# Token rows kept whole in DRAM between the experts of a decoder step, in place of quarter rows in partition order

**Profile.** The page is one execution under the profiler, slowest core; times in us unless marked ns, Lnnn a source line. Parts: engine busy times, 40 slices in busy tenths (PEclk is TensorE's granted clock), DMA queues, the critical chain, the costliest instruction groups (busy, mean ns, idle before and its releaser), DMA issues.

```text
span 1433.8 us, 35440 instructions
## 1 busy us (share of the span) xinstructions
PE 1399.6 (98%) x16073; PEld 847.8 (59%) x16073; DVE 434.1 (30%) x917; ACT 299.1 (21%) x551; POOL 208.3 (15%) x253
## 2 busy tenths in 40 slices
PE   7998999999999889999999999999999999999998
PEld 7885899999999564354354344344344344344345
DVE  7866656665597533110110110110110110110121
ACT  5445544343464543000000000000000000000000
POOL 4623230000065443200000000000000000000410
PEclk9999999999999989999999999999999999999999
DMA  9749795445664267999999999999999999999994
GB/s 323 252 137 299 253 327 197 159 121 155 217 208 168 97 237 288 362 418 420 417 418 420 417 419 419 407 419 419 407 419 419 409 416 418 407 419 419 401 407 186
DMA packets 162523, 470.31 MB, mean 328 GB/s; under 512 B 10304, under 2 KB 102848, under 8 KB 133440
## 3 DMA queue, kind: packets, MB, share of 16 engines
q1 hardware_dynamic: 154016, 438.56, 78.9%
q0 software_dynamic: 8352, 29.43, 5.7%
HBM read 450.26 MB, written 17.69 MB: 326 GB/s over the span
## 4 chain that ended last, share of the span: by engine, by line
PE 92%; DVE 2%; DMA 2%; SPq 1%; ACT 1%; issue 1%; POOL 0%; DVEq 0%; ACTq 0%
PE psum L1157 40%; PE psum L1197 20%; PE psum L333 9%; PE psum L334 8%; PE psum L335 8%; PE psum L867 1%; DMA keys_a<-in_cache_a_k 1%; DVE wlo L329 1%; PE psum L803 1%; SPq L411 1%; SPq L412 1%; ACT whi L325 1%; PE psum L733 0%; PE psum L852 0%; DMA raw<-in_cache_b_v 0%
## 5 line engine op out<-in xcount | busy, mean ns | idle before, releaser
L1157 PE MATMUL psum<-wexp,xg 128*32 128x512 f32 (+1 forms) x6144 | 579.2, 539 | 0.0
L1157 PEld LDWEIGHTS psum<-wexp,xg 128*32 128x32 f32 x6144 | 199.4, 110 | 374.8 <-issue 373.3
L1197 PE MATMUL psum<-wexp,act 128*32 128x256 f32 x5376 | 291.5, 379 | 0.0
L1968 DVE TENSOR_TENSOR am<-sg,psum 128x512 f32<-128x512 f32 (+1 forms) x48 | 26.9, 616 | 747.0 <-PE psum L1157 672.8
L1197 PEld LDWEIGHTS psum<-wexp,act 128*32 128x32 f32 x5376 | 174.7, 110 | 117.1 <-issue 3.1
L333 PE MATMUL psum<-hh,whi 128*128 128x288 f32 x696 | 207.5, 298 | 2.8 <-DVE wlo L329 2.8
L334 PE MATMUL psum<-hl,whi 128*128 128x288 f32 x696 | 205.3, 295 | 0.0
L335 PE MATMUL psum<-hh,wlo 128*128 128x288 f32 x696 | 205.1, 295 | 0.0
L329 DVE TENSOR_TENSOR wlo<-raw,whi 128x2048 fp32r<-128x2048 f32 (+1 forms) x66 | 144.8, 2194 | 49.0 <-ACT whi L325 49.0
L333 PEld LDWEIGHTS psum<-hh,whi 128*128 128x128 f32 x696 | 130.8, 188 | 11.8 <-issue 8.3
L713 POOL DMA_INDIRECT mixed<-o_rows,rowi x24 | 22.3, 927 | 761.4 <-DMA o_rows<-out_rows 754.4
(11 more groups left out here) (300 smaller groups left out, 1069.9 us busy)
## 6 DMA issues: line engine op xcount, KB each, us to landing
wexp<-in_w_moe SPq DMA_DIRECT2D x224, 1024.0 KB, 14.5
wexp<-in_w_moe SPq DMA_DIRECT2D x128, 768.0 KB, 13.5
raw<-in_w_gu_dense SPq DMA_DIRECT2D x22, 1024.0 KB, 5.2
wexp<-in_w_moe SPq DMA_DIRECT2D x32, 512.0 KB, 16.5
raw<-in_w_qkv_a SPq DMA_DIRECT2D x12, 1024.0 KB, 10.4
raw<-in_w_down_dense SPq DMA_DIRECT2D x16, 704.0 KB, 4.7
raw<-in_w_q_b SPq DMA_DIRECT2D x6, 1024.0 KB, 5.2
keys_a<-in_cache_a_k SPq DMA_DIRECT2D x20, 256.0 KB, 3.3
```

The costliest lines, as they stand in the source:

```text
L1157: ins = nc.tensor.matmul(ps[NG * part + r][32 * j:32 * j + 32, 0:wd], xg[:, r, 32 * k:32 * k + 32], wexp[:, q % RING, wd * j:wd * j + wd], ...
L1197: ins = nc.tensor.matmul(ps[6 + r // 2][32 * j:32 * j + 32, 256 * (r % 2):256 * (r % 2) + 256], act[:, r, 32 * kk:32 * kk + 32], wexp[:, q ...
L1968: V.tensor_tensor(am[:, r, 0:wd], sg[:, r, 0:wd], ps[NG + r][:, 0:wd], ALU.mult).then_inc(sem("gated_up"), 1)
```

**Old kernel.**

| what | value |
|---|---|
| time, median of 3 runs | 1435.73 us (1434.31 to 1440.35) |
| profiled execution, own time | 1435.59 us |
| its span in the trace | 1433.8 us |
| TensorE busy | 1399.6 us, 98% |
| VectorE (DVE) busy | 434.1 us, 30% |
| ScalarE (ACT) busy | 299.1 us, 21% |
| GpSimd (POOL) busy | 208.3 us, 15% |
| DMA, mean over the span | 328 GB/s |

**Computes.**

```python
def moe_ffn(x, w_router, w_gu, w_down):
    logits = jnp.einsum('nd,de->ne', x, w_router, preferred_element_type=jnp.float32)
    top_val, top_idx = lax.top_k(logits, TOP_K)
    gates = jax.nn.softmax(top_val, axis=-1).astype(x.dtype)
...
    def run_block(args):
        toks, e = args
        return swiglu(x_pad[toks], w_gu[e], w_down[e])
...
    return jnp.sum(out[dest_orig].reshape(n, TOP_K, d) * gates[..., None], axis=1)
...
h = rmsnorm(tok, norm_ffn[l])
f = moe_ffn(h, w_router[l // 2], w_gu_moe[l // 2], w_down_moe[l // 2])
tok = tok + f
```

**Change tried.** A block becomes 96 whole rows of 4 KB in DRAM. A token is scattered, and later gathered, as one row, by 6 indirect DMAs each way. The load of a block and the store of a result move 96 rows to or from 96 partitions, and the way between rows and the layout that TensorE wants (32 slots by 256 floats in each of 12 places) is made by 12 transposes on VectorE and by 12 copies on ScalarE per expert. The row numbers need fewer steps of arithmetic, and counts of semaphores follow.

```diff
         zeros = at("zeros", 92928, [P, NG, 256])
         am = at("am", 78848, [P, NG, 512])
         pm = at("pm", 86016, [P, 3, P])
-        xgs = at("xgs", 89088, [P, NG, 256])
+        xgs = at("xgs", 89088, [P, D])
+        out_toks = at("out_toks", 73728, [P, D])
         rw = sb("rw", [P, KD, NE])
         rwg = at("rwg", 96256, [P, KD, 32])
         ovw = at("ovw", 96256, [P, 256])
...
         sel = at("sel", 93696, [P, 12, 3 * NE])
         pslot = at("pslot", 94848, [P, 3, NE])
         gslot = at("gslot", 94944, [P, 3, NE])
-        rowf = at("rowf", 92160, [P, 4, 3, 4])
-        rowi = at("rowi", 92352, [P, 4, 3, 4], I32)
-        rowe = at("rowe", 92544, [P, 6])
+        rowf = at("rowf", 93184, [P, 4, 3])
+        rowi = at("rowi", 93312, [P, 4, 3], I32)
         mst = at("mst", 95264, [P, 3, 8])
         ovf = at("ovf", 95360, [P, 12, 2 * NE])
         tabf = at("tabf", 96128, [P, 16])
         tab = at("tab", 96192, [P, 16], I32)
-        h_rows = nc.dram_tensor("h_rows", (NBLK, P, NG, 256), F32, kind="Internal").ap()
-        o_rows = nc.dram_tensor("o_rows", (NBLK + 1, P, NG, 256), F32, kind="Internal").ap()
-        h_parts, o_parts = (x.rearrange("b p r d -> (b p r) d") for x in (h_rows, o_rows))
+        h_rows = nc.dram_tensor("h_rows", (NBLK, CAP, D), F32, kind="Internal").ap()
+        o_rows = nc.dram_tensor("o_rows", (NBLK + 1, CAP, D), F32, kind="Internal").ap()
+        h_flat, o_flat = (x.rearrange("b s d -> (b s) d") for x in (h_rows, o_rows))
+
+        def whole(rows, i):
+
+            return rows[i].rearrange("s d -> (s d)").rearrange("(p n) -> p n", p=P)
+
+        def block_rows(rows, n):
+
+            return rows[bass.ds(n, 1)].rearrange("b s d -> (b s) d")
+
         T_E, T_H, T_N = 0, OVER + 1, 2 * OVER + 2
         pgt = sb("pgt", [1, 2 * NSEQ], I32)
         qs = sb("qs", [P, 2])
...
                     expert_load(n, q, e if q < PER else e_next)
                     if q == RING + 2:
 
-                        eng.wait_ge(sem("out_copied"), 2 * n + 2)
-                        eng.dma_start(o_rows[bass.ds(n, 1)].rearrange("b p r d -> p (b r) d"), out_rows[:, :, :])\
+                        eng.wait_ge(sem("out_copied"), n + 1)
+                        eng.dma_start(block_rows(o_rows, n), out_toks[0:CAP, :])\
                             .then_inc(sem("last_stored" if last else "out_stored"), 16)
                     if q == 20 and not last:
 
-                        eng.wait_ge(sem("rows_moved"), 384)
+                        eng.wait_ge(sem("rows_moved"), 96)
                         eng.wait_ge(sem("xg_ready"), n + 1)
-                        eng.dma_start(xgs[:, :, :], h_rows[bass.ds(h_next, 1)].rearrange("b p r d -> p (b r) d")).then_inc(sem("xg_loaded"), 16)
+                        eng.dma_start(xgs[0:CAP, :], block_rows(h_rows, h_next)).then_inc(sem("xg_loaded"), 16)
 
 
             def entry(at, most):
...
             for c in range(3):
                 w = TB[c][1]
                 for i in range(2):
-                    for j in range(4):
-                        nc.gpsimd.indirect_dma_start(h_parts, bass.IndirectOffsetOnAxis(ap=rowi[0:w, i, c, j:j + 1], axis=0),
-                                                     htok[0:w, c, 256 * j:256 * j + 256], None).then_inc(sem("rows_moved"), 16)
-
-            eng.wait_ge(sem("rows_moved"), 384)
+                    nc.gpsimd.indirect_dma_start(h_flat, bass.IndirectOffsetOnAxis(ap=rowi[0:w, i, c:c + 1], axis=0),
+                                                 htok[0:w, c, :], None).then_inc(sem("rows_moved"), 16)
+
+            eng.wait_ge(sem("rows_moved"), 96)
             eng.wait_ge(sem("last_stored"), 16)
             for i in range(2):
                 for c, (t0, w) in enumerate(TB):
-                    for j in range(4):
-                        nc.gpsimd.indirect_dma_start(mixed[i][0:w, c, 256 * j:256 * j + 256], None, o_parts,
-                                                     bass.IndirectOffsetOnAxis(ap=rowi[0:w, 2 + i, c, j:j + 1], axis=0)).then_inc(sem("rows_moved"), 16)
+                    nc.gpsimd.indirect_dma_start(mixed[i][0:w, c, :], None, o_flat,
+                                                 bass.IndirectOffsetOnAxis(ap=rowi[0:w, 2 + i, c:c + 1], axis=0)).then_inc(sem("rows_moved"), 16)
             for b in "ab":
                 eng.wait_ge(sem(f"k_stored_{b}"), 32)
                 eng.wait_ge(sem(f"v_stored_{b}"), 32)
...
                 nc.scalar.activation(qs[:, 0:1], eps, ACT.Silu)
                 eng.wait_ge(pieces_used, PER * n + PRE)
                 eng.wait_ge(sem("out_stored"), 16 * n + 16)
-                for i in range(2):
-                    out_copy(i, "out_copied")
+                for r in range(NG):
+                    for j in range(4):
+                        row = slice(32 * j, 32 * j + 32)
+                        ins = nc.scalar.activation(out_toks[32 * r:32 * r + 32, 256 * j:256 * j + 256],
+                                                   ps[6 + r // 2][row, 256 * (r % 2):256 * (r % 2) + 256], ACT.Copy)
+                ins.then_inc(sem("out_copied"), 1)
                 for r in range(NG):
                     silu(0, r)
                 if last:
...
             starts = ov(2).rearrange("p (e b) -> p e b", b=2)[:, :, 0]
             V.scalar_tensor_tensor(out=ovf[:, 3, 0:NE], in0=starts, scalar=float(CAP), in1=con("extra"), op0=ALU.mult, op1=ALU.add)
             V.tensor_tensor(s3(10), pslot[:, :, :], con("row0").rearrange("p (c e) -> p c e", e=NE), ALU.add)
-            V.tensor_scalar(s3(7), pslot[:, :, :], 2 * CAP + 0.5, None, ALU.is_gt)
             chain(V.tensor_scalar(s3(8), pslot[:, :, :], CAP + 0.5, None, ALU.is_gt))
-            chain(V.scalar_tensor_tensor(out=s3(6), in0=s3(8), scalar=-float(CAP), in1=pslot[:, :, :], op0=ALU.mult, op1=ALU.add))
-            chain(V.scalar_tensor_tensor(out=s3(6), in0=s3(7), scalar=-float(CAP), in1=s3(6), op0=ALU.mult, op1=ALU.add))
-            V.tensor_scalar(s3(11), s3(6), 64.5, None, ALU.is_gt)
             chain(V.tensor_tensor(s3(8), s3(8), ovf[:, 3, 0:NE].unsqueeze(1).to_broadcast([P, 3, NE]), ALU.mult))
             chain(V.tensor_tensor(s3(10), s3(10), s3(8), ALU.add))
-            V.scalar_tensor_tensor(out=s3(11), in0=s3(6), scalar=32.5, in1=s3(11), op0=ALU.is_gt, op1=ALU.add)
-            chain(V.scalar_tensor_tensor(out=s3(10), in0=s3(10), scalar=4.0, in1=s3(6), op0=ALU.mult, op1=ALU.subtract))
-            chain(V.scalar_tensor_tensor(out=s3(10), in0=s3(11), scalar=-95.0, in1=s3(10), op0=ALU.mult, op1=ALU.add))
             V.tensor_tensor(s3(8), s3(4), s3(10), ALU.mult)
             chain(V.tensor_tensor(s3(9), s3(5), s3(10), ALU.mult))
-            V.tensor_reduce(rowe[:, 0:3], s3(8), AXX, ALU.add)
-            chain(V.tensor_reduce(rowe[:, 3:6], s3(9), AXX, ALU.add))
-
-            quarter = iota[:, 0, 0:4].unsqueeze(1).to_broadcast([P, 6, 4])
-            to_h, to_o = (rowf[:, 2 * i:2 * i + 2].rearrange("p k c j -> p (k c) j") for i in range(2))
-            chain(V.scalar_tensor_tensor(out=to_h, in0=quarter, scalar=float(CAP), in1=rowe[:, :].unsqueeze(2).to_broadcast([P, 6, 4]),
-                                         op0=ALU.mult, op1=ALU.add))
-            chain(V.tensor_scalar(to_o, to_h, 4.0 * CAP + 1.0, None, ALU.add))
-            chain(V.tensor_scalar(to_h, to_h, 1.0, None, ALU.add))
-            V.tensor_copy(rowi.rearrange("p k c j -> p (k c j)"), rowf.rearrange("p k c j -> p (k c j)")).then_inc(sem("route_ready"), 1)
+            V.tensor_reduce(rowf[:, 0, :], s3(8), AXX, ALU.add)
+            chain(V.tensor_reduce(rowf[:, 1, :], s3(9), AXX, ALU.add))
+            chain(V.tensor_scalar(rowf[:, 2:4, :], rowf[:, 0:2, :], float(CAP), None, ALU.add))
+            V.tensor_copy(rowi.rearrange("p k c -> p (k c)"), rowf.rearrange("p k c -> p (k c)")).then_inc(sem("route_ready"), 1)
 
             chain(V.tensor_reduce(tabf[:, T_N:T_N + 1], ov(0), AXX, ALU.max))
             V.tensor_scalar(tabf[:, T_N:T_N + 1], tabf[:, T_N:T_N + 1], float(OVER), None, ALU.mult)
...
                 for half in range(2):
                     if half == 1 and last:
 
-                        eng.wait_ge(sem("rows_moved"), 768)
+                        eng.wait_ge(sem("rows_moved"), 192)
                         eng.wait_ge(sem("x_rows"), 6)
                         eng.wait_ge(sem("route_ready"), 4)
                         for i in range(6):
...
 
                     eng.wait_ge(pieces_used, PER * n + PRE + EXP_GU)
                     eng.wait_ge(sem("xg_loaded"), 16 * n + 16)
-                    V.transpose(xg[:, :, :].rearrange("p r n -> p (r n)"), xgs[:, :, :].rearrange("p r n -> p (r n)")).then_inc(sem("xg_ready"), 1)
+                    for r in range(NG):
+                        for j in range(4):
+                            ins = V.transpose(xg[32 * j:32 * j + 32, r, :], xgs[32 * r:32 * r + 32, 256 * j:256 * j + 256])
+                    ins.then_inc(sem("xg_ready"), 1)
 
```

(6 more changed lines are left out.)

**Forecast.** The prediction took TensorE to set the time in the expert stage, with the ring covering weight loads; savings and added work summed to 0 us, give or take 1, giving 1435 us, range 1432 to 1439.

**After the run.** Change in run time: +0.66%.

The kernel after the change takes 1444.69 us (median of 10 runs, 1442.13 to 1447.51) where the one before takes 1434.13 us (10 runs beside it): a ratio of 1.0066, 95% interval 1.0048 to 1.0083, so 10.6 us slower. The profiled execution took 1451.44 us, 6.8 us above that median and 15.9 us above the profiled execution before (1435.59 us). Of these 15.9 us 4.8 us lie ahead of the experts: their first matmul stands at 558.61 us, at 553.78 us before. Across all profiled executions of this study that point moves between 548 and 559 us. The comparison of traces therefore goes by the expert stage, from that matmul to the end of the span: 891.2 us after, 880.0 us before.

The account below looks back on a forecast made before the run.

Parts of the forecast that it names:

- the sum: Expert stage, on the path that ends last: gains and additions together 0 us, give or take 1.
- the right way to lose: Expert stage: 96-row moves spread worse over DMA engines, drain the ring; 7.5 us; slower by over 0.5% given 0.07.
- that rival: Strongest way to be slower: half a microsecond more in each of fifteen 96-row moves, 1443 us; over 0.5% slower given 0.07.
- TensorE was busy without a gap: Expert stage, 560 to 600 us: TensorE sets the time at full granted clock, eight weight pieces in 20 us, 2.5 us each.
- the wait of 10.6 us on the weight queue: First set of indirect DMAs held the weight queue 10.6 us; the ring covered it, so removing it gives nothing.
- the 36 indirect DMAs saved: POOL, two sets: 18 fewer in each free about 22 us of POOL twice, where nobody waits.
- VectorE's wait for the mixed rows: Last expert: second indirect DMA set makes VectorE wait 15.4 us, but TensorE does not wait there.
- the copies and transposes: Per expert: twelve ScalarE copies, at most 5.8 us, and twelve VectorE transposes of the same order; both fit beside TensorE.

**Why the prediction was wrong, and where it was right.**

**The main cause.** The block load into 96 SBUF partitions slows the weight loads beside it, and that drains the ring of weight pieces until TensorE waits. With that load alone put back to 128 partitions, and all the rest of the change kept, the kernel took 1434.26 us against 1444.69 us; a load of 128 rows of 4 KB, a third more bytes, did the same (1434.74 us). The kernel before with the load cut to 96 partitions of 3 KB, a quarter fewer bytes, became slower, 1440.38 us. While the second of the seven loads runs, all engines move 273 to 299 GB/s in place of 415, and a 6 KB weight packet takes 328 to 353 ns in place of 238. What the 6 KB weight packets took above 236 ns, summed and divided by 16 engines, rose by 10.6 us (from 7.1 to 17.7 us). That this equals the rise in time is no rule: in the kernel before with a load of 96 x 4 KB it came to 17.9 us too, and the time rose by 17 us.

**The step that failed** was the sum: 0 us, give or take 1, for what the change adds; 10.6 us were measured. It priced the copies and the transposes on ScalarE and VectorE, and had no term for the new form of the block load. The prediction had written down the right way to lose, that moves of 96 rows spread worse and drain the ring with DMA nearly full, at 7.5 us from half a microsecond in each of fifteen moves, but gave any loss of over 0.5% a chance of 0.07. The runs show that seven of the moves, the loads, lose, while the second store from 96 rows runs at 424 GB/s. A load costs more than half a microsecond: in the second one, three windows of 4 us at 337, 281 and 362 GB/s in place of 418 fall short by 1.1 MB, which is 2.6 us at full rate. Through five experts the ring's reserve paid for this: each took 108 to 109 us, as before. TensorE first waited for a piece in the sixth, at 1139.8 us; the sixth and the seventh then took 111.1 and 111.7 us, 2.7 and 3.3 us more than before, and the eighth 4.0 us more. The eighth has no block load; which transfer slows TensorE there, with the ring empty, was not tried. So that the 1443 us of that rival lie near the measured 1444.69 us is luck: too many moves, each too cheap, and no reserve. That the loads "spread worse" over the DMA engines is not shown, for the engines' busy share stayed at 0.99 to 1.04.

**What misled was that TensorE was busy without a gap in the trace.** It was true, and it said that TensorE set the time; it did not say by how little. The trace before held the warning: with a busy share of 1.01 and about 418 GB/s in most slices of the expert stage, DMA was full too; a piece landed 14.5 us after issue; and a ring of twelve pieces used up at 2.3 us each (72.2 us for 32) covers about 27 us. After the change a piece lands in 20.3 us on the median, and the loads on the chain take 23 to 29 us.

**What held.** The prediction said that the wait of 10.6 us on the weight queue, the 36 indirect DMAs saved and VectorE's wait for the mixed rows would give nothing when they went, and that the copies and transposes would fit. With the load put back to 128 partitions and all of this kept, the time is that of before (ratio 1.0004, 0.9990 to 1.0018), although a piece then lands in 11.1 us and not 14.5: gains and costs together come to nothing. The copies (12 x 374 ns = 4.5 us in an expert) and the transposes (12 x 432 ns = 5.2 us) are in that kernel. The scatter was also tried by itself: put back to 24 DMAs, which brings back a wait of 9.4 us on the weight queue, the change took 1445.04 us, within noise of the 1444.69 us without.

**The mechanism under the load is open.** The Trainium skill, "SBUF — State Buffer", section "Door 1: The DMA port swizzle", says that a transfer's rate hangs on how many of the 16 SBUF ports its partitions reach, and that partitions 0 to 63 reach only half of them. By that page 64 of the 96 rows go through eight ports, 32 KB to a port where an even spread has 24 KB; at its 27.2 GB/s a port this makes an estimated 0.3 us more for a load. The direction agrees with the runs; the 2.6 us measured here do not follow from it alone. No run here shows which engine wrote which partition, or why a store from the same 96 partitions is not slowed. Nor was a load into another set of partitions tried, so whether it is these partitions or the count of 96 that is slow is not shown.

**What to carry to other kernels.**

When a DMA stream runs beside TensorE at nearly the same rate, cost every added transfer by its shape as well as by its bytes, and read the reserve (time to land against the depth of the ring) before calling a slower transfer free. A load into 96 of 128 partitions can slow the loads that run beside it; here a load with 32 more rows that nobody uses made the kernel 10 us faster. A busy share of DMA near 1 tells nothing of this: look at GB/s in windows of a few microseconds.

**What the runs showed of the hardware that was not expected.**

A load of DRAM rows into partitions 0 to 95, beside a full stream of weights, took all DMA engines together from 415 down to between 273 and 299 GB/s (second load of each kernel), whether the rows were 3 or 4 KB long, and lengthened the 6 KB packets of the weights by 38% to 48%. A load into 128 partitions (415 and 416 GB/s) and a store from 96 (424 GB/s) did not. Once the ring was empty, an expert with such a load took 2.7 to 3.3 us longer in the kernel after. An indirect DMA of up to 128 rows cost POOL 932 ns at 4 KB a row and 927 ns at 1 KB.
